# An expert stream on one core: small experts' down product packed into one pass less, the last down chunk multiplied unsplit as float32, and the final sums loaded in twelve pieces

### What is the reference?

```python
logits = h @ w_router + b_router                 # float32
top_v, top_e = top_k(logits, 4)                  # 4 of 32 experts for each token
gate = softmax(top_v)
# for each expert e, on the tokens that chose it:
hu  = x @ w_up[e] + b_up[e]                      # 1024 -> 2048
g   = minimum(hu[:, 0::2], 7.0)
u   = clip(hu[:, 1::2], -7.0, 7.0)
act = (u + 1.0) * g * sigmoid(1.702 * g)
y   = act @ w_down[e] + b_down[e]                # 1024 -> 1024
# each token: the sum of its four y, times the gates
y_out = LN(alpha * h + moe + (p @ w_ple) * sigmoid(h @ w_plg))
```

### What does the change do?

For a small item the hidden rows are laid out as the input rows already were: the low part goes into columns 64 to 127 of `act_hi`, the product has two passes, and VectorE adds the lower half of the result (first copied by ScalarE to `y_low`) to the upper half. The last of the four down chunks is no longer split, for any item: TensorE multiplies it from the load's buffer as float32 in one pass. So ScalarE and VectorE split eleven chunks of an item, not twelve, and the load that takes that chunk's buffer next waits for TensorE. The second half of a large item's turned rows goes into banks 4 and 5, after the result that lay there was read, and no longer waits for banks 6 and 7. A small item's turner is one constant (`folder`). The result rows come in twelve loads, each with its own wait; the mean and the squares of the last normalisation are accumulated by ScalarE, between VectorE's sums of the next group.

```diff
-        PER = 12
+        PER, SPLIT = 12, 11
...
+                if t == (3 if last else 11):
+                    sp.wait_ge(chunk_used, i * PER + (8 + t + 1 + 3))
+                else:
+                    sp.wait_ge(lo_ready, i * SPLIT + (8 + t + 1))
                 weights_to(e, c, buf)
...
-            sp.dma_start(y_tok[0], rows[0:128]).then_inc(y_here[0], 16)
-            sp.dma_start(y_tok[1], rows[128:256]).then_inc(y_here[1], 16)
-            for n in range(2):
-                sp.dma_start(chunk_in[4 + n][0:64], rows[256:320, n * SLOT:(n + 1) * SLOT]).then_inc(y_here[2], 16)
+            rows = y_dram.rearrange("(t k) d -> t k d", k=TOPK)
+            for m in range(3):
+                for k in range(TOPK):
+                    sp.dma_start(y_tok[m][k], rows[m * 128:m * 128 + MT[m], k]).then_inc(y_here[m * TOPK + k], 16)
...
                 with pe.If(many_slots > 0):
-                    turn_half(turner, 1)
-                    pe.wait_ge(turned_read, i * 2 + 1)
-                    turn_half(ident[:, HALF:CAP], 1)
+                    turn_half(ident[:, 0:HALF], 6).then_inc(hu_turned, 1)
+                    if not begin:
+                        pe.wait_ge(y_ready, i)
+                    turn_half(ident[:, HALF:CAP], 4).then_inc(hu_turned, 1)
                 with pe.If(many_slots < 1):
-                    turn_half(turner, 2)
+                    turn_half(folder, 6).then_inc(hu_turned, 2)
...
+                def product(passes, rows):
+                    for q in range(3):
+                        at = (first + q) % 3
+                        pe.wait_ge(hi_ready, ready + (q + 1))
+                        for n_pass, (x, w) in enumerate(passes):
+                            if w is w_lo:
+                                pe.wait_ge(lo_ready, ready + (q + 1))
+                            for a, c in ((0, 0), (0, 1), (1, 0), (1, 1)):
+                                last = mm(psum[0:CAP, 4 + c, :], x[:, 2 * q + a], w[:, at, a * D + c * 512:a * D + c * 512 + 512],
+                                          q == 0 and n_pass == 0 and a == 0, False)
+                        last.then_inc(chunk_used, 1)
+                    pe.wait_ge(w_here[buf], i * 32 + ((first + 3) // 6 * 16 + 16))
+                    for a, c in ((0, 0), (0, 1), (1, 0), (1, 1)):
+                        last = mm(psum[0:rows, 4 + c, :], act_sb[:, 6 + a, 0:rows], raw[:, a * D + c * 512:a * D + c * 512 + 512], False, a == 1)
                     last.then_inc(chunk_used, 1)
+
+                with pe.If(many_slots > 0):
+                    product(((act_hi, w_hi), (act_lo, w_hi), (act_hi, w_lo)), CAP)
+                with pe.If(many_slots < 1):
+                    product(((act_hi, w_hi), (act_hi, w_lo)), HALF)
...
+            def result_sum(i, many_slots):
+
+                with dve.If(many_slots < 1):
+                    dve.wait_ge(y_half, i + 1)
+                    VE.tensor_tensor(y_rows[0:HALF].rearrange("p (c n) -> p c n", c=2), psum[0:HALF, 4:6, :],
+                                     y_low.rearrange("p (c n) -> p c n", c=2), ADD).then_inc(y_ready, 1)
...
+            def norm_rows(m):
+                M, a = MT[m], acc[0:MT[m], m]
+                dve.wait_ge(std2_ready, m + 1)
+                v = y_std[0:M, m:m + 1]
+                tail(VE.reciprocal(v, v))
+                tail(VE.scalar_tensor_tensor(out=a, in0=a, scalar=y_mu[0:M, m:m + 1], in1=ln2[0:M, 0], op0=ADD, op1=MUL))
+                VE.scalar_tensor_tensor(out=a, in0=a, scalar=v, in1=ln2[0:M, 1], op0=MUL, op1=ADD).then_inc(y_out, 1)
+
+            weigh_choices(0)
+            weigh_choices(1)
+            spread_of(0)
+            norm_rows(0)
+            weigh_choices(2)
+            spread_of(1)
+            norm_rows(1)
+            spread_of(2)
+            norm_rows(2)
```

More of the change, by code:

```diff
@@ L291, in build @@
         stats2, mv2, rstd2 = ec.take(2, 6), ec.take(2), ec.take(1)
-        turner, turn_fold, few, many_f = ec.take(HALF), ec.take(HALF), ec.take(NI + 8), ec.take(NI + 8)
+        y_sum, y_mu, y_sq, y_std = ec.take(3), ec.take(3), ec.take(3), ec.take(3)
+        folder, many_f = ec.take(HALF), ec.take(NI + 8)
         ln2 = split(hu, (2, D))
@@ L948, in up_product, with down_product @@
                     product(((x_hi, w_hi), (x_hi, w_lo)))
-            def down_product(i, s, first):
+            def down_product(i, first, many_slots):
                 pe.wait_ge(act_hi_ready, i + 1)
                 pe.wait_ge(act_lo_ready, i + 1)
[L953 to L961, removed]
+                ready = i * SPLIT + first
+                buf = (first + 3) % 6
+                raw = chunk_in[buf]
+                def product(passes, rows):
[12 more added lines that the diff above has]
+                        last = mm(psum[0:rows, 4 + c, :], act_sb[:, 6 + a, 0:rows], raw[:, a * D + c * 512:a * D + c * 512 + 512], False, a == 1)
                     last.then_inc(chunk_used, 1)
+                with pe.If(many_slots > 0):
+                    product(((act_hi, w_hi), (act_lo, w_hi), (act_hi, w_lo)), CAP)
+                with pe.If(many_slots < 1):
+                    product(((act_hi, w_hi), (act_hi, w_lo)), HALF)
             def is_many(i):
@@ L967, in item @@
             def item(i, begin, end):
-                turn_hidden(i, is_many(i), i + 1 if end == NE else i + 2)
+                here = is_many(i)
+                turn_hidden(i, here, i + 1 if end == NE else i + 2, begin)
                 if end < NE:
-                    up_product(i + 1, i * PER + 8, is_many(i + 1))
+                    up_product(i + 1, i * PER + 8, i * SPLIT + 8, is_many(i + 1))
                 if end < NE - 1:
@@ L975, in item @@
                     pe.wait_ge(y_ready, i)
-                down_product(i, i * PER + (16 if end < NE else 8), 16 if end < NE else 8)
+                down_product(i, 16 if end < NE else 8, here)
             def stream(r):
@@ L1194, in hidden_high, with is_many, result_copy @@
-            def hidden_high(i):
-                act.wait_ge(act_ready, i + 1)
-                SE.activation(act_hi, act_sb, ACT.Copy).then_inc(act_hi_ready, 1)
+            def is_many(i):
+                return act.value_load(many_i[0:1, bass.ds(i, 1)], min_val=0, max_val=1)
+            def result_copy(i, used, many_slots):
+                with act.If(many_slots > 0):
+                    act.wait_ge(chunk_used, used + 3)
+                    act.wait_ge(y_sent, i * 16 + 16)
+                    SE.activation(y_rows[:, 0:512], psum[:, 4, :], ACT.Copy).then_inc(y_half, 1)
+                    SE.activation(y_rows[:, 512:D], psum[:, 5, :], ACT.Copy).then_inc(y_ready, 1)
+                with act.If(many_slots < 1):
+                    act.wait_ge(chunk_used, used + 3)
+                    act.wait_ge(y_sent, i * 16 + 16)
+                    SE.activation(y_low.rearrange("p (c n) -> p c n", c=2), psum[HALF:CAP, 4:6, :], ACT.Copy).then_inc(y_half, 1)
@@ new lines, in squash, with hidden_high @@
+            def squash(i, many_slots):
+                with act.If(many_slots > 0):
+                    act.wait_ge(g_ready, i + 1)
+                    SE.activation(act_sb, gg, ACT.Sigmoid, scale=SALPHA).then_inc(e_ready, 1)
+                with act.If(many_slots < 1):
+                    act.wait_ge(g_ready, i + 1)
+                    SE.activation(act_sb[:, :, 0:HALF], gg[:, :, 0:HALF], ACT.Sigmoid, scale=SALPHA).then_inc(e_ready, 1)
+            def hidden_high(i, many_slots):
+                with act.If(many_slots > 0):
+                    act.wait_ge(act_ready, i + 1)
+                    SE.activation(act_hi, act_sb, ACT.Copy).then_inc(act_hi_ready, 1)
+                with act.If(many_slots < 1):
+                    act.wait_ge(act_ready, i + 1)
+                    SE.activation(act_hi[:, :, 0:HALF], act_sb[:, :, 0:HALF], ACT.Copy).then_inc(act_hi_ready, 1)
@@ L1209, in item @@
                 if not begin:
-                    result_copy(i - 1, s)
+                    result_copy(i - 1, s, is_many(i - 1))
+                here = is_many(i)
                 if n == 4:
[L1212 to L1215, removed]
+                    squash(i, here)
+                    hidden_high(i, here)
+                    result_copy(i, s + 4, here)
                     return
                 part(3)
-                squash(i)
+                squash(i, here)
                 part(4)
-                hidden_high(i)
+                hidden_high(i, here)
                 for t in range(5, 10):
@@ L1226, in item @@
                     rows_copy(i + 2)
-                part(11)
             def stream(r):
@@ L1765, in hidden_rows, with half @@
                 bias = bup[:, bass.ds(e, 1)].rearrange("p a (s j) -> p (a s) j", s=2)
-                sums = [psum[:, 6 + s, :].rearrange("p (j n) -> p j n", j=8) for s in range(2)]
-                def half(cols, turned, bank_read, g_done, weight, at):
+                def half(cols, at_bank, turned, bank_read, g_done, weight, at):
```

(48 more changed lines are left out.)

93 lines of the change are left out of this document (45 added, 48 removed).

### What did one profiled run look like?

How to read it: one execution, slowest core, us unless ns; L and a number is a source line. 1 busy time by engine, 2 the same in 40 slices (tenths; PEclk the granted TensorE clock), 3 DMA queues, 4 the chain that set the end, 5 groups by cost and what they waited for, 6 DMA issues and landing times.

```text
span 1706.7 us, 22653 instructions
## 1 busy us (share of the span) xinstructions
PE 1470.8 (86%) x6949; PEld 1136.5 (67%) x6950; DVE 1289.7 (76%) x1327; ACT 1007.1 (59%) x878; POOL 306.2 (18%) x416
## 2 busy tenths in 40 slices
PE   6983677899989999999999999999998999999950
PEld 4761566554447777777777777777887778778740
DVE  0246564764568899999799999999878997998836
ACT  0111323510147788887688888788756876887620
POOL 5303988800300100010000100100000010000000
PEclk9995787769888999999899999999988999999875
DMA  9984353151348999999799999999977998899742
GB/s 354 359 244 142 91 203 142 28 192 53 134 189 328 350 387 390 384 393 382 261 384 383 390 384 388 384 383 393 362 271 273 389 393 321 327 391 366 272 148 71
DMA packets 123930, 498.52 MB, mean 292 GB/s; under 512 B 20977, under 2 KB 46146, under 8 KB 89618
## 3 DMA queue, kind: packets, MB, share of 16 engines
q1 hardware_dynamic: 103122, 454.56, 70.4%
q0 software_dynamic: 14768, 29.16, 4.9%
q10 hardware_dynamic: 5984, 14.11, 2.4%
HBM read 499.43 MB, written 26.25 MB: 308 GB/s over the span
## 4 chain that ended last, share of the span: by engine, by line
PE 50%; DVE 18%; issue 13%; ACT 8%; SPq 6%; DMA 5%; DVEq 1%; ACTq 0%; POOL 0%; POOLq 0%
PE psum L533 47%; DVE w_lo L1743 9%; ACT w_hi L1205 5%; SPq L388 4%; PE psum L536 3%; DMA arena<-in_w_up 3%; DMA early<-in_pages 1%; DVE arena L1799 1%; DVE arena L1871 1%; DVE arena L1262 1%; DVE arena L1390 1%; DVE arena L1389 1%; DVE arena L1291 1%; ACT arena L1183 1%; SPq L385 1%
## 5 line engine op out<-in xcount | busy, mean ns | idle before, releaser
L1743 DVE TENSOR_TENSOR w_lo<-arena,w_hi 128x2048 fp32r<-128x2048 f32 x384 | 860.9, 2287 | 53.1 <-ACT w_hi L1205 48.8
L1205 ACT ACTIVATE w_hi<-arena 128x2048 fp32r<-128x2048 f32 x376 | 715.3, 1917 | 235.0 <-PE psum L533 234.4
L533 PE MATMUL psum<-w_hi,x_split 128*128 128x512 f32 x2208 | 580.8, 398 | 11.2 <-DVE x_split L1806 6.1
L533 PEld LDWEIGHTS psum<-w_hi,x_split 128*128 128x128 f32 x2208 | 416.8, 191 | 98.7 <-issue 8.5
L533 PE MATMUL psum<-w_lo,x_split 128*128 128x512 f32 x1536 | 432.8, 404 | 49.6 <-DVE w_lo L1743 44.9
L533 PE MATMUL psum<-arena 128*128 128x64 f32 (+10 forms) x2258 | 398.5, 352 | 50.9 <-DMA arena<-in_w_in 17.0
L533 PEld LDWEIGHTS psum<-arena 128*128 128x128 f32 (+4 forms) x2258 | 316.9, 207 | 134.3 <-issue 76.6
L533 PEld LDWEIGHTS psum<-w_lo,x_split 128*128 128x128 f32 x1536 | 282.4, 191 | 155.0 <-DVE w_lo L1743 101.8
L1942 POOL DMA_INDIRECT y_dram<-y_part,arena x32 | 49.9, 1559 | 1044.0 <-ACT y_part L1188 952.4
L536 PE MATMUL psum<-arena 128*128 128x128 f32 (+4 forms) x501 | 80.2, 312 | 66.5 <-ACT arena L1067 28.9
L536 PEld LDWEIGHTS psum<-arena 128*128 128x128 f32 (+4 forms) x501 | 66.0, 158 | 81.3 <-issue 37.3
(11 more groups left out here) (216 smaller groups left out, 758.8 us busy)
## 6 DMA issues: line engine op xcount, KB each, us to landing
arena<-in_w_up SPq DMA_DIRECT2D x256, 1024.0 KB, 7.3
arena<-in_w_down SPq DMA_DIRECT2D x128, 1024.0 KB, 6.9
early<-in_pages SPq DMA_DIRECT2D x160, 128.0 KB, 2.6
arena<-in_w_in ACTq DMA_DIRECT2D x23, 512.0 KB, 7.3
arena<-in_pages POOLq DMA_DIRECT2D x32, 128.0 KB, 7.9
early<-in_pages POOLq DMA_DIRECT2D x32, 128.0 KB, 6.6
arena<-in_pages SPq DMA_DIRECT2D x32, 128.0 KB, 2.2
early<-in_w_plg SPq DMA_DIRECT2D x1, 4096.0 KB, 14.7
```

The lines of the kernel that those rows point to most:

```text
L533: return TE.matmul(out, lhsT, rhs, start=start, stop=stop, skip_group_check=True)
L1205: SE.activation(w_hi[:, (8 + t) % 3], chunk_in[(8 + t) % 6], ACT.Copy).then_inc(hi_ready, 1)
L1743: VE.tensor_tensor(w_lo[:, at], chunk_in[buf], w_hi[:, at].bitcast(f32), SUB).then_inc(lo_ready, 1)
```

### What were the times without the change?

| | us |
|---|---|
| time, median of 3 runs | 1720.52 |
| the profiled execution's own time | 1708.54 |
| its span in the trace | 1706.7 |
| PE busy in the span | 1470.8 |
| DVE busy | 1289.7 |
| ACT busy | 1007.1 |

### Did it help?

Change in run time: -2.6%.

The time fell from 1720.83 us (median of 4 runs) to 1677.65 us (median of 4, 1666.7 to 1679.64): ratio 0.9741, 95% interval 0.9707 to 0.9775. The forecast was 1700 us with a range of 1686 to 1712.

The account below looks back on a forecast made before the run. The prediction took DMA to bound small items and TensorE the large-item stretches: tail 14 us plus stream 7 make 21 less, minus 1 for branches and clears, giving 1700 us, 8 times in 10 between 1686 and 1712.

Parts of the forecast that it names:

- Around a large item TensorE sets the pace, at clock 0.87.: Five stretches around large items: TensorE, not loads, bounds them; 1 to 2 us gained at each, about 7 in all.
- the small item behind a large one catch up: Small items behind a large one need 2 to 5 us less TensorE work each, so they drain the filled buffers.
- With small items the DMA engines are at their limit, so less engine work gives next to nothing.: Small items in the expert stream: DMA share 1.00 at 396 GB/s, so less engine work gives 0 to 5 us overall.
- The tail gives 12 us, the last down product 2 more.: End of kernel: sums and norms 8 us, first result load 4 us sooner, last down product 2 us net; 14 together.
- the one for sums and norms: Tail: sums and norms go from 33 to 25 us; twelve weighings stay, three norms shrink from about 6 to under 3.
- The float32 price: Unsplit down chunk: a float32 matmul costs between 0.43 and 1.1 us on TensorE, a split one about 0.28.
- The fear of the unsplit chunk's buffer: Expert stream: late-freed buffer delays loads, 1.2 us for each of 27 small items, 32 us, ending at 1738; slower 0.06.

Follow-up runs that it names:

- packed part alone: Kernel after with the last down chunk split again like the others; small items' two-pass down product with folding sum and the new tail stay: 1699.46 us, ratio 0.9895.

### Why was the prediction wrong?

It had the direction and not the size: 1700 us was forecast, 1686 at the lowest, and 1677.65 was measured. Of the forecast's 20 us, 14 were the tail's and 6 the stream's. In the traces the stream of experts, from the first scatter of results (one for each of 32 items) to the last, got 36.2 us shorter and the stretch behind it 5.0.

**The main cause.** The largest part of the gain is an edit that the forecast read and gave no price: the second half of a large item's turned rows goes into free banks and no longer waits for VectorE (the second turn below). Made alone on the kernel before, it took the time from 1717.24 (median of the runs beside it) to 1686.9 us (ratio 0.9826 [0.9768, 0.9885]) and the stream from 1095.0 to 1065.1 us in the traces, 29.9 us. The wait itself was 1.8 to 2.2 us at each of the five large items. Behind the first one TensorE's granted clock stood at 0.51 for ten us, 1.2 in place of 2.4 GHz, and it fell behind the other four too (to 0.50 to 0.57 in windows of 4 us); with the wait gone it stayed at 1.00 at all five, and the longest intervals there fell by 5.2 to 6.7 us each. The Trainium skill, "TensorE: Matmul & The Clock Gate", section "Part 1: The HAM clock gate", says that the half clock is the default state and that activity releases it, and its section "A second HAM failure mode: psum-queue depth-cycling" tells of short idle times between groups of matmuls that make the clock swing; the two levels and a fall behind a pause are what these traces show. In the changed kernel the same edit is worth less, 14.7 us of time: with the wait put back alone it took 1692.37 us.

**"Around a large item TensorE sets the pace, at clock 0.87."** TensorE's share was read rightly: 62.6% of the chain of waits from 1235 to 1325 us in the trace of before. The failed step is that 0.87 was taken as a state of the stage. It was an average of 1.00 and 0.5, and its low part had a cause inside the diff. So each large item was put at 1 to 2 us, about 7 in all; the nine intervals around the five large items got 21.8 us shorter. Nor did the small item behind a large one catch up, as the forecast had it: that interval went from 33.2 to 34.3 us.

**"With small items the DMA engines are at their limit, so less engine work gives next to nothing."** The premise is false, although the share read 1.00. With half the bytes of every weight load the share fell to 0.61 and the small items stayed 33.16 us apart; the changed kernel with half loads kept its 32.4 us. The trace of before had a sign of it: among the waits from 1006 to 1105 us, all small items, none ended on a weight load, though the chain of waits passes through one load that landed 0.1 us before ScalarE took it. The engines set the pace, and small items went from 33.16 to 32.40 us apart. Over the 20 intervals of small items that is 9.5 us, where 0 to 5 were put for the whole stream (and left out of the sum); the first interval got another 4.3 us shorter, and why was not separated. The Trainium skill, "Perfetto Trace Analysis", section "Identifying the Most-Contended Engine", calls the occupancy of the DMA engines misleading. These runs agree: a share of 1.00 and one of 0.61 went with the same interval.

**The two parts that name the change.** Together they gave nothing clear of the spread. With both undone and the rest kept, the kernel takes 1673.26 us (1671.76 to 1674.52), against 1677.65 (1666.7 to 1679.64) with both; the streams are 1055.5 and 1058.8 us. The packed part alone takes 1699.46, the unsplit chunk alone 1702.74. Small items lie 32.95 us apart with neither, 32.72 packed, 34.00 unsplit, 32.40 with both. On TensorE four float32 matmuls of 0.9 us replace twelve of 0.23 (eight where packed), 3.6 for 2.8 us. A reading that fits, though no run isolates it, is that this hurts while TensorE is the fuller engine (38.4 us of 40 with the unsplit chunk alone, VectorE 33.6) and pays once packing has relieved it and VectorE has got the folding sum of 1.2 us. With the packed part alone part of the loss is the clock's, which falls in more places.

What the pair gains at the first and the small intervals of the stream (6.9 us) is lost around the large items (10.3 us). There the folding sum, VectorE's sum of the upper and the lower half of a small item's result, makes that result late; TensorE pauses 1.54 us between the halves, and the clock falls to 0.53 again. With the fold and the copy ahead of it moved before the third split chunk, and nothing else, that pause went and the kernel took 1656.76 us (ratio to before 0.965 [0.959, 0.9709]), 20.9 us less; 14.7 of the 16.8 us of its stream lie around the large items.

**The rest of the stream.** Against the kernel with the second turn alone, the one with neither named part has a stream 9.6 us shorter: 4.7 us over the 20 small intervals, 2.9 at the first and 2.0 at the others. It also has the sigmoid and the high part of a small item's hidden rows at half width, and a constant as the matrix that turns them, where VectorE made one for each item. The three operations in the trace of before (line, engine, what, count, busy us, mean ns; two of ScalarE, one of VectorE):

```profile
L1196 ACT ACTIVATE x_split<-arena 128x1024 fp32r<-128x1024 f32 x3 | 3.2, 1061 | 0.6 <-DVE arena L1799 0.6
L1192 ACT ACTIVATE arena<-arena 128x1024 f32<-128x1024 f32 x3 | 3.1, 1043 | 0.0
L1758 DVE SCALAR_TENSOR_TENSOR arena<-arena 128x64 f32<-128x64 f32 x3 | 0.8, 282 | 0.0
```

and what the first two became in the kernel after; the third is gone:

```profile
L1235 ACT ACTIVATE x_split<-arena 128x512 fp32r<-128x512 f32 x1 | 0.6, 634 | 0.9 <-DVE arena L1842 0.9
L1227 ACT ACTIVATE arena<-arena 128x512 f32<-128x512 f32 x1 | 0.6, 615 | 0.0
```

Which of them gives how much was not separated.

**"The tail gives 12 us, the last down product 2 more."** From the last scatter to the end it took 55.85 us before and 50.85 after, 5.0 us; with the old tail put back the changed kernel took 1686.28 us, 8.6 more. The failed term is the one for sums and norms, put at 33 us before and 25 after: from the first weighing to the last store it took 32.9 us and then still 30.1. The weighings were to run back to back behind a first load 4 us sooner. The first weighing did start 5.0 us after the first load's issue in place of 8.2, but the later loads came slower than VectorE used them: it waited another 1.1, 0.3, 1.1 and 2.4 us before four of the weighings of the first two groups. From the last scatter to the first load's issue it took 4.3 us in place of 3.3. The last down product gave 1.6 us (13.51 to 11.94), and the sum behind it took 1.2 back; both lie in the stream.

**The float32 price.** The row of the early stage gave 0.43 us for a record, and it was taken as a lower bound for a matmul. Four float32 matmuls leave eight records in the new trace, 3.6 us together, so a matmul is two records and 0.9 us, inside the forecast's 0.43 to 1.1. Split ones cost 0.23 us at full clock. The 0.28 of the forecast came from a last down product in which the clock was at half for a part of it, and from a row of busy times in which each group of four, started 0.9 us apart, counts 1.07 us.

**The fear of the unsplit chunk's buffer**, the forecast's way to a slower kernel, didn't come true: were the loads late because of it, half loads would have helped the changed kernel, and they left its stream at 1059.3 us against 1058.8.

**How far the parts add up.** Second turn 29.9, half-wide operations and constant turning matrix 9.6, less 3.3 for the two named parts together, make the 36.2 us of the stream by construction, since each is the difference to the kernel before it in that order; with 5.0 for the tail it is 41.2 us. What this can be held against is the 43.2 us between the medians, 2 us more. The terms are from single traces and belong to this order of adding the parts: in the changed kernel the second turn is worth 14.4 us of stream, since part of its gain is given back there.

### What carries over to other kernels?

Where the mean granted clock of a stage is below 1, look for the pause ahead of each fall before taking the mean as a price: a wait of about 2 us in mid-stream cost about 6 us, and the half clock behind it is the larger part of that. A DMA share of 1.00 doesn't say that anybody waits for the loads; look whether waits end on landings, and halve the bytes if in doubt. Where two engines are both nearly full, work moved from one to the other can't be priced one part at a time: each of the two parts cost 26 us or more alone (with the packed one partly through the clock), and both together nothing clear of the spread.

### What did the runs show of the hardware that was not expected?

- In the kernels before and after, each of nine pauses of TensorE of 1.5 to 2.2 us ahead of 64-column matmuls was followed by a granted clock of about half, for 7 to 10 us where it was measured; without the pause the same matmuls kept the clock at 1.00. With the packed part alone the clock also fell behind a pause of 0.56 us, and didn't behind one of 0.57: what decides it stays open.
- Weight loads ran at a DMA share of 1.00 and 396 GB/s without setting the pace; with half the bytes the share was 0.61 and the interval the same to 0.02 us.
- A float32 matmul of 128x512 from SBUF took 0.9 us in two records at full clock, a float32r one 0.23 us from start to start.
